# A 2,048-wide encoder layer on one core: token-tile order and fewer early gain rows at the opening, reordered gains and 128-column sums at the end

**Trace summary.** The page is one execution under the profiler, slowest core; times in us unless marked ns, Lnnn a source line. Parts: engine busy times, 40 slices in busy tenths (PEclk is TensorE's granted clock), DMA queues, the critical chain, the costliest instruction groups (busy, mean ns, idle before and its releaser), DMA issues.

```text
span 2396.5 us, 36486 instructions
## 1 busy us (share of the span) xinstructions
PE 2385.7 (100%) x16091; PEld 2349.8 (98%) x16091; DVE 1184.4 (49%) x928; ACT 818.0 (34%) x716; POOL 120.2 (5%) x58
## 2 busy tenths in 40 slices
PE   9999999999999999999999999999999999999999
PEld 8999999999999999999899899999999999999998
DVE  5444444444444446566685357444434444444445
ACT  5232323232323234353542434232323232233224
POOL 0000000000000001000000002000000000000000
PEclk9999999999999999999999999999999999999999
DMA  7444444444444444536353134444444444444442
GB/s 237 143 156 141 156 143 155 143 155 144 153 145 152 147 151 141 185 101 186 94 152 130 36 124 141 147 152 147 151 148 149 149 149 150 148 150 148 151 146 80
DMA packets 192456, 345.96 MB, mean 144 GB/s; under 512 B 10696, under 2 KB 33743, under 8 KB 192399
## 3 DMA queue, kind: packets, MB, share of 16 engines
q1 hardware_dynamic: 188784, 336.29, 43.4%
q0 software_dynamic: 2288, 7.60, 0.9%
q10 hardware_dynamic: 1326, 1.23, 0.2%
HBM read 339.45 MB, written 5.65 MB: 144 GB/s over the span
## 4 chain that ended last, share of the span: by engine, by line
PE 99%; DVE 0%; ACT 0%; DMA 0%; issue 0%; POOL 0%; ACTq 0%; DVEq 0%; POOLq 0%
PE ps L1427 31%; PE ps L1429 31%; PE ps L1428 31%; PE ps L1644 0%; PE ps L1691 0%; PE ps L1924 0%; PE ps L1532 0%; PE ps L1650 0%; PE ps L1871 0%; DVE work L1049 0%; PE ps L1831 0%; PE ps L1623 0%; PE ps L1839 0%; PE ps L1688 0%; PE ps L1836 0%; PE ps L1868 0%
## 5 line engine op out<-in xcount | busy, mean ns | idle before, releaser
L1427 PE MATMUL ps<-mov_hi,w_hi 128*128 128x320 f32 x3568 | 1108.2, 311 | 1.6 <-DVE w_lo L1127 1.2
L1429 PE MATMUL ps<-mov_hi,w_lo 128*128 128x320 f32 x3568 | 1103.3, 309 | 0.0
L1428 PE MATMUL ps<-mov_lo,w_hi 128*128 128x320 f32 x3568 | 1103.3, 309 | 0.0
L931 DVE TENSOR_TENSOR w_lo<-raw,w_hi 128x2048 fp32r<-128x2048 f32 x312 | 715.2, 2292 | 738.0 <-ACT w_hi L548 737.8
L548 ACT CAST w_hi<-raw 128x2048 fp32r<-128x2048 f32 x312 | 595.8, 1909 | 1417.3 <-PE ps L1429 1415.7
L1427 PEld LDWEIGHTS ps<-mov_hi,w_hi 128*128 128x128 f32 x3568 | 670.6, 188 | 4.2 <-issue 2.2
L1428 PEld LDWEIGHTS ps<-mov_lo,w_hi 128*128 128x128 f32 x3568 | 670.7, 188 | 0.4
L1429 PEld LDWEIGHTS ps<-mov_hi,w_lo 128*128 128x128 f32 x3568 | 670.4, 188 | 0.0
L1427 PE MATMUL ps<-h_hi,w_hi 128*128 128x320 f32 x1488 | 461.2, 310 | 0.0
L1428 PE MATMUL ps<-h_lo,w_hi 128*128 128x320 f32 x1488 | 461.1, 310 | 0.0
L1429 PE MATMUL ps<-h_hi,w_lo 128*128 128x320 f32 x1488 | 461.1, 310 | 0.0
(11 more groups left out here) (226 smaller groups left out, 764.3 us busy)
## 6 DMA issues: line engine op xcount, KB each, us to landing
raw<-in_ffn_w_up SPq DMA_DIRECT2D x88, 1024.0 KB, 5.1
raw<-in_ffn_w_down SPq DMA_DIRECT2D x88, 1024.0 KB, 5.0
raw<-in_ffn_w_gate SPq DMA_DIRECT2D x87, 1024.0 KB, 5.1
raw<-in_w_in SPq DMA_DIRECT2D x28, 1024.0 KB, 5.5
raw<-in_w_out SPq DMA_DIRECT2D x16, 1024.0 KB, 5.1
raw<-in_mla_w_uq SPq DMA_DIRECT2D x12, 256.0 KB, 4.2
raw<-in_w_in SPq DMA_DIRECT2D x4, 640.0 KB, 4.1
work<-in_x_prompt SPq DMA_DIRECT2D x8, 256.0 KB, 7.1
```

The source lines that it names most:

```text
L931: dve.tensor_tensor(w_lo[:, n % SPLIT_SLOTS, :], raw[:, n % RAW_SLOTS, :], w_hi[:, n % SPLIT_SLOTS, :].bitcast(F32), ALU.subtract).then_in ...
L1427: pe.matmul(out, w[0], x[0], start=first, stop=False)
L1428: pe.matmul(out, w[0], x[1], start=False, stop=False)
L1429: return pe.matmul(out, w[1], x[0], start=False, stop=last)
```

**Old kernel.**

| what | us |
|---|---|
| median of 3 runs (lowest, highest) | 2397.8 (2397.79, 2398.67) |
| the profiled execution, its time | 2398.37 |
| the profiled execution, its span | 2396.5 |
| TensorE busy, in 16,091 products | 2385.7 |
| VectorE busy | 1184.4 |
| ScalarE busy | 818.0 |
| DMA, mean over the span | 144 GB/s |

**Computes.**

```python
D_MODEL, D_FF = 2048, 5632

def _rmsnorm(x, g):
    xf = x.astype(jnp.float32)
    y = xf * lax.rsqrt(jnp.mean(xf * xf, axis=-1, keepdims=True) + EPS)
    return (y * g.astype(jnp.float32)).astype(x.dtype)

def _swiglu(x, w_gate, w_up, w_down):
    return (jax.nn.silu(x @ w_gate) * (x @ w_up)) @ w_down

# _trunk, one layer
x = x + 0.5 * _swiglu(_rmsnorm(x, ffn1_norm[l]), ffn1_w_gate[l], ffn1_w_up[l], ffn1_w_down[l])
y, st = _token_mix(_rmsnorm(x, mix_norm[l]), ...)   # differential and latent attention
x = x + y
x = x + 0.5 * _swiglu(_rmsnorm(x, ffn2_norm[l]), ffn2_w_gate[l], ffn2_w_up[l], ffn2_w_down[l])
...
y = _rmsnorm(x, final_norm)
```

**Change tried.** Opening: ScalarE's queue loads only the sixteen rows of the first norm; the other gains' rows and the lambdas move behind the first weight unit's landing in GpSimd's queue, and their transposes behind the spread of the first norm's factors in unit 3. x still comes by the same queue in the same order, but its first column block has one semaphore for each token tile, and TensorE transposes the block's four feature tiles token tile by token tile. The warm-up grows from ten to twelve products, six more stand behind the transposes, a small activation is placed ahead of ScalarE's first wait, ScalarE copies the first four tiles to `xT`, and unit 1 is made ready in four parts, as unit 0 was.

End: the order of drains, folds, squares and gains changes, the last four tiles are multiplied by the gain on VectorE, the first output job is transposed ahead of the sums, and the sums multiply by all 128 columns of `ones`.

```diff
 
             sp.dma_start(tab[:, 0:C_STACK], table[:, 0:C_STACK]).then_inc(id_in, 16)
             def x_load(q):
-                cols = slice(UC * q, UC * q + UC)
-                for t, (r0, rows) in enumerate(TOK):
-                    src = x_prompt[0, r0:r0 + rows, cols] if t < 2 else x_sample[0, :, cols]
-                    sp.dma_start(wk(X_TOK + t * D + UC * q, UC, slice(0, rows)), src).then_inc(x_in[q], 16)
+                for t in range(3):
+                    sp.dma_start(x_tokens(q, t), x_part(q, t)).then_inc(x_in[q] if q else x_first[t], 16)
             def ffn_loads(u0, gate, up, down):
                 if u0 == 0:
...
         @block.gpsimd
         def _(pool):
             pool.memset(ones[:, :], 1.0).then_inc(ones_set, 1)
+            pool.wait_ge(raw_in[0], 16)
             for c, v in enumerate((lq1, lq2, lk1, lk2)):
                 pool.dma_start(wk(S_LROWS, HALF, slice(c, c + 1)), v).then_inc(lam_in, 16)
+            for col, g, n in ((G_MIX, mix_norm[0], KT), (G_F2, ffn2_norm[0], KT), (G_FIN, final_norm, KT),
+                              (G_SUB, da_subln[0], 1), (G_Q, q_norm[0], 4), (G_KV, kv_norm[0], 2)):
+                pool.dma_start(wk(S_ROWS, P, slice(col, col + n)),
+                               g.rearrange("(j p) -> j p", p=P)).then_inc(gains_in, 16)
             def add_squares(e):
 
...
                     act.copy(h_hi[:, 0:4 * T], wk(F_H, 4 * T)).then_inc(h_hi_done, 1)
                 for j in range(8):
-                    next_hi(u0 + j)
+                    if f == 0 and j == 0:
+                        first_moving_hi(1)
+                        for k in range(UK):
+                            first_part_hi(1, k)
+                    else:
+                        next_hi(u0 + j)
                     if f == 1 and j == 0:
                         out_steps(3)
-                    if f == 0 and j < 3:
-                        first_moving_hi(j + 1)
-                        sum_x(j)
+                    if f == 0 and j == 1:
+                        first_moving_hi(2)
+                        sum_x(0)
+                        sum_x(1)
+                    if f == 0 and j == 2:
+                        sum_x(2)
+                        first_moving_hi(3)
                     if j == 2:
                         root(2) if f else x_roots()
                     if j == 4:
...
                 def tail_steps():
                     square_tile(0)
-                    gain_chunk(2)
+                    act.wait_ge(squared, 11)
+                    gain(8)
+                    gain(9)
                     square_tile(1)
-                    act.wait_ge(sq_tile, 2)
-                    gain(12)
-                    gain(13)
                     square_tile(2)
-                    act.wait_ge(sq_tile, 3)
-                    gain(14)
+                    gain(10)
+                    gain(11).then_inc(y_gained, 1)
                     square_tile(3)
-                    act.wait_ge(sq_tile, 4)
-                    gain(15).then_inc(y_gained, 1)
                 for q in range(4):
                     next_hi(u0 + FFN_UNITS - 4 + q)
...
                 moving_hi(2, q, G_F2)
 
-            for col, g, n in ((G_F1, ffn1_norm[0], KT), (G_MIX, mix_norm[0], KT), (G_F2, ffn2_norm[0], KT),
-                              (G_FIN, final_norm, KT), (G_SUB, da_subln[0], 1), (G_Q, q_norm[0], 4),
-                              (G_KV, kv_norm[0], 2)):
-                act.dma_start(wk(S_ROWS, P, slice(col, col + n)),
-                              g.rearrange("(j p) -> j p", p=P)).then_inc(gains_in, 16)
+            act.dma_start(wk(S_ROWS, P, slice(0, KT)),
+                          ffn1_norm[0].rearrange("(j p) -> j p", p=P)).then_inc(gains_first, 16)
             def x_tile_hi(j):
                 act.wait_ge(x_turned, j + 1)
                 act.activation(mov_hi[:, j, :], ps[:, x_bank(j), 0:T], ACT.Copy,
                                scale=gains[:, G_F1 + j:G_F1 + j + 1]).then_inc(x_hi, 1)
 
+            def first_part_hi(n, k):
+
+                if n == 1 and k == 0:
+                    act.wait_ge(raw_in[1], raw_value(1, 0))
+                cols = slice(UC * k, UC * k + UC)
+                act.copy(w_hi[:, n, cols], raw[:, n, cols]).then_inc(first_hi if k < UK - 1 else hi_done, 1)
+
             def first_moving_hi(q):
                 for j in range(4 * q, 4 * q + 4):
                     x_tile_hi(j)
...
                 act.wait_ge(x_mean, 1)
                 act.activation(xs[:, 3:6], xs[:, 0:3], ACT.Sqrt).then_inc(x_root, 1)
 
+            act.wait_ge(tok_set, 1)
+            act.activation(tok[:, 11:12], tok[:, 10:11], ACT.Copy, scale=tok[:, 9:10])
             act.wait_ge(gains_set, 1)
-            for k in range(UK):
+            x_tile_hi(0)
+            act.wait_ge(first_in[0], 16)
+            first_part_hi(0, 0)
+            for k in range(1, UK):
                 x_tile_hi(k)
                 act.wait_ge(first_in[k] if k < UK - 1 else raw_in[0], 16)
-                act.copy(w_hi[:, 0, UC * k:UC * k + UC],
-                         raw[:, 0, UC * k:UC * k + UC]).then_inc(first_hi if k < UK - 1 else hi_done, 1)
+                first_part_hi(0, k)
+            for k in range(UK):
+                act.wait_ge(x_lo, k + 1)
+                act.copy(xT[:, k, :], ps[:, x_bank(k), 0:T]).then_inc(x_copied, 1)
             ffn(0, 0, 0)
             def z_steps(z):
...
                                              ALU.mult, ALU.add).then_inc(drained, 1)
                 for j in range(8):
-                    next_lo(u0 + j)
+                    if f == 0 and j == 0:
+                        x_tiles_lo(1, between=lambda: [first_part_lo(1, k) for k in range(UK)])
+                    else:
+                        next_lo(u0 + j)
                     if f == 1 and j < 2:
                         moving_lo(2, 2 + j, G_F2)
-                    if f == 0 and j < 3:
+                    if f == 0 and j in (1, 2):
                         x_tiles_lo(j + 1)
                     if j == 2:
                         norm(2, 4 * ((g0 + 1) % 2)) if f else x_norm()
...
                                              ALU.mult, ALU.add).then_inc(y_tile, 1)
                 drain_last(0)
+                drain_last(1)
                 dve.wait_ge(squared, 11)
                 link(fold(F_SQ, F_SQ + 2 * T, 2 * T))
                 link(fold(F_SQ, F_SQ + T, T))
-                drain_last(1)
+                drain_last(2)
                 link(fold(F_ACC, F_SQ, T))
                 dve.wait_ge(sq_tile, 1)
                 link(fold(F_ACC, F_GS, T))
-                drain_last(2)
                 dve.wait_ge(sq_tile, 2)
                 fold(F_ACC, F_GS + T, T).then_inc(acc_ready, 1)
                 drain_last(3)
+                for m in range(4):
+                    dve.wait_ge(sq_tile, m + 1)
+                    last = dve.tensor_scalar(xT[:, 12 + m, :], xT[:, 12 + m, :], gains[:, G_FIN + 12 + m:G_FIN + 13 + m],
+                                             None, ALU.mult)
+                last.then_inc(y_last, 1)
             dve.memset(xs[:, :], 1.0)
             dve.memset(tok[:, :], 1.0).then_inc(tok_set, 1)
...
             def copy_x(j):
                 dve.tensor_copy(xT[:, j, :], ps[:, x_bank(j), 0:T]).then_inc(x_copied, 1)
 
-            def x_tiles_lo(q):
+            def x_tiles_lo(q, between=None):
                 for j in range(4 * q, 4 * q + 4):
                     x_tile_lo(j)
+                if between is not None:
+                    between()
+                for j in range(4 * q, 4 * q + 4):
                     copy_x(j)
+
+            def first_part_lo(n, k):
+
+                dve.wait_ge(first_hi if k < UK - 1 else hi_done, 3 * n + k + 1 if k < UK - 1 else n + 1)
+                cols = slice(UC * k, UC * k + UC)
+                dve.tensor_tensor(w_lo[:, n, cols], raw[:, n, cols], w_hi[:, n, cols].bitcast(F32),
+                                  ALU.subtract).then_inc(first_lo if k < UK - 1 else lo_done, 1)
             def x_norm():
 
...
             def x_spread_out():
                 dve.wait_ge(x_spread, 1)
                 dve.tensor_copy(rstd[:, :], ps[:, 4, 0:T]).then_inc(x_rstd, 1)
+                dve.wait_ge(gains_turned, 3)
+                dve.tensor_copy(gains[:, KT:G_ALL], ps[:, 5, KT:G_ALL]).then_inc(gains_set, 1)
+                dve.tensor_copy(lamin[:, 0:4], ps[0:HALF, 6, 0:4]).then_inc(gains_set, 1)
+                dve.wait_ge(gains_set, 3)
                 dve.wait_ge(x_rstd, 2)
             dve.wait_ge(gains_turned, 1)
-            dve.tensor_copy(gains[:, :], ps[:, 0, 0:G_ALL]).then_inc(gains_set, 1)
-            dve.tensor_copy(lamin[:, 0:4], ps[0:HALF, 0, 128:132]).then_inc(gains_set, 1)
+            dve.tensor_copy(gains[:, 0:KT], ps[:, 0, 0:KT]).then_inc(gains_set, 1)
             dve.wait_ge(gains_set, 1)
-            for k in range(UK):
+            x_tile_lo(0)
+            first_part_lo(0, 0)
+            for k in range(1, UK):
```

(96 more changed lines are left out.)

**Predicted.** TensorE is busy in nearly all of the span, so only the time before its first product and behind its last can change. Sum: -1.2 - 1.6 + 0.4 - 1.0 = -3.4 us, giving 2394.4 us, range 2391.8 to 2397.0.

**After the run.** The kernel needs nearly the same time, 0.13% less.

The changed kernel takes 2395.42 us, the median of 21 runs (2394.78 to 2397.91), against 2398.41 us before in 21 runs beside them (2397.79 to 2399.06): 3.0 us less, a ratio of 0.9987 with a 95% interval of 0.9981 to 0.9993. The profiled execution has a span of 2393.3 us against 2396.5 us, 3.2 us less, and TensorE is busy for 2382.7 us of it.

A forecast was written before the change was run, and what follows sets the result against it.

The forecast's parts named there:

- First product near 10.5 us, 1.2 us earlier: Opening: gain-row wait and table load leave the path, nine transposes at about 0.22 us precede the first operand; 1.2 us saved.
- The clock, 1.6 us: Opening, first products: with almost no TensorE gap, 16 products take 2.4 us at 0.148 us each, not 4.00; 1.6 us saved.
- The stream between the ends stays as it is: Between TensorE's first and last product: the stream was claimed unchanged, with no term in the sum.
- The deferred transposes, 0.4 us: Transposes put off from the opening: claimed to cost about 0.4 us.
- The end, 1.0 us less: Behind the last product: 128-column sums hold the clock, transposes finish 1 to 2 us sooner; stores limit the gain to 1.0 us.
- The rival, wide sums at 0.23 us a pass and a low clock,: Both ends: first product at 12.2 us, wide sums add 1.9 us, time about 2400.5 us; no chance of its own given.

**Why the prediction came out.**

It forecast 2394.4 us, 3.4 us less than the 2397.8 us of before; measured were 2395.42 us, 3.0 us less than the 2398.41 us of the kernel before in the runs beside it. The total was close, but its parts were not: by the traces the opening brought 3.4 us where the sum had 2.4 us, and the end cost 0.2 us where the sum had a gain of 1.0 us. That these two misses nearly cancel was luck.

**The main cause is the opening.** With the changed opening and the old end the kernel took 2395.12 us, with the old opening and the changed end 2398.80 us, against 2398.37 us before and 2395.42 us with both. The opening's gain is made where TensorE reaches the transposes of x's second column block, in the middle of the first weight unit: at 13.61 us instead of 17.26 us. In the traces with the changed opening the last product starts 2363.94 to 2364.00 us behind that point, so what is won or lost there reaches the end.

**First product near 10.5 us, 1.2 us earlier: right in kind, too small.** In the profiled execution it started at 8.91 us, 2.76 us earlier; in two other traces with the same opening at 9.99 and 9.82 us, 1.7 to 1.9 us earlier. The forecast had taken nine transposes at the 0.22 us of the old opening. They ran at the upper level of the clock: the twelve took 1.48 us, against 2.79 us before. The rest of the difference in the profiled execution is its warm-up, which ended at 5.47 us where the forecast had 6.5 us; in the two others it ended at 6.4 and 6.5 us. The load that ended the wait before, at 7.26 us, was read as that of a gain row; the trace names a lambda row. With the 1.28 us table load back in front of the first operand the kernel took 2396.25 us, 0.83 us more. With TensorE waiting for the lambda rows again it took 2396.33 us, 0.91 us more, with two of the eleven runs at 2398.95 us; in the one of these two that was traced, TensorE stood idle for 2.1 us behind its warm-up and the clock then read 0.50 until 14 us. The wait for the other gain rows was not put back alone. The Trainium skill, on its page "ScalarE: Activation LUTs", section "What ACT_TABLE_LOAD costs", puts a table load at about 1283 ns; the trace agrees, with 1.28 us.

**The clock, 1.6 us: right in kind, a little too small.** The 24 products from the first one to the second block's transposes took 3.6 us instead of 5.6 us (11.67 to 17.26 us before), 2.0 us less. With the warm-up cut to one product and none behind the transposes the first product started as early, at 8.93 us, but stepped by 0.267 us up to 13.06 us, and the kernel took 2396.75 us, 1.33 us more.

**Missing from the forecast: the next bound of the opening.** In the profiled execution x's second block lands at 13.36 us, and TensorE stood still for 1.1 us before it, from about 12.5 to 13.61 us. A first product more than some 3.6 us ahead of that point wins nothing further. In two other traces with this opening the block landed near 12.9 us, and kernels whose first product started at 9.82 and 9.99 us reached the block's transposes at 13.42 and 13.58 us, without a wait. So the early start of the profiled execution, some 1 us ahead of theirs, was lost again.

**The stream between the ends stays as it is: right, to 0.24 us, but not of itself.** With the old opening TensorE once reached the second block's transposes 0.43 us sooner (16.83 us), and the third weight unit still waited for its operands until 32.53 us, against 32.48 us before, so that the last product started no sooner. With the changed opening, which also makes unit 1 ready in four parts, gives the first copies to ScalarE and moves the sums of the squares, the products run through that place without a wait. No run took these parts out alone, so their share of the gain is not known.

**The deferred transposes, 0.4 us: right.** The transposes of the other gain rows and of the lambdas, which moved into unit 3, take 0.33 us there.

**The end, 1.0 us less: the step that failed.** The forecast was that sums of 128 columns hold the clock, that the transposes then finish 1 to 2 us sooner, and that the stores let 1.0 us of that through. The transposes did finish 1.7 us sooner behind the last product, and the clock stood at 1.00 where it had averaged 0.62. That the wide sums did this is not shown: with sums of one column the clock held too, behind the changed opening, in the old end and in the new one. And the stores let almost nothing through: from the issue of the first store the span goes on for 10.1 to 10.4 us in every trace, with late transposes and with early ones. In the old end the trace with the held clock is 0.30 us shorter behind the last product than the one with the low clock, against the forecast's 1.0 us. What sets the end in these traces is the first store's own start, and the wide sums delay it: by the chain of waits they take 2.66 us instead of 2.22 us, and 5.46 us instead of 5.06 us pass from the last product to the first store. With the sums put back to one column and the rest of the new end kept, this is 4.94 us and the kernel took 2394.99 us. The Trainium skill says on "DMA: Bandwidth & Descriptors", in its rules for kernel authors, that spreading transfers over several issuing engines brings no bandwidth, since they run on the same 16 DMA engines. The trace fits that: twelve stores from two queues held 0.96 to 0.99 of the engines from 2384 to 2392 us in the changed kernel; one queue alone was not tried.

**The rival, wide sums at 0.23 us a pass and a low clock,** with the first product at 12.2 us and the time at 2400.5 us, did not come about: the passes of the sums took 0.15 us each (2.66 us over 18), and the added passes behind the transposes ended ahead of the first product. A part of it was real, the sums' longer time on the end's path, with 0.4 us instead of 1.9 us.

**What to carry to other kernels.**

Time won ahead of a long stream reaches the end only as far as the next arrivals let it; look up when the second block of data lands, and when the operands of the next units are ready, before pricing an earlier first product. Where the last thing is a run of stores that fills the DMA engines, look first at the moment of the first store: here transposes that ended 1.7 us sooner behind the last product moved the end by 0.3 us at most, while 0.4 us on the path from the last product to that store went through. An idle gap behind a warm-up can undo its clock, as the traced run at 2398.96 us shows, so the waits that follow a warm-up are to be moved or filled together with it. And check a sum's parts against the trace even where its total came out.

**What the runs showed of the hardware.**

- The same 24 warm-up passes took 4.32, 4.47, 4.85, 5.38 and 5.49 us in five traces. In the three of them with the same opening (4.47, 5.38 and 5.49 us) the first product moved with the warm-up: 8.91, 9.82 and 9.99 us. The Trainium skill says on "TensorE: Matmul & The Clock Gate", section "What's actually happening", that the activity monitor runs free of the kernel's start and that the moment of the rise therefore varies. These durations agree that it varies; the cause itself no run here shows.
- At the start of a span the granted clock column can mislead: in the kernel with one warm-up product it reads 1.00 from 8 to 14 us, while the products step by 0.267 us, the 1.2 GHz level, up to 13.06 us. Early in a span the step from one product to the next is the better witness.
- One kernel had two times: with the lambda wait back, nine runs at about 2396.3 us and two at 2398.95 us, with the clock at 0.50 from 8 to 14 us in the one that was traced.
- Narrow sums do not always cost the clock: in the kernel before, it fell to 0.50 from 2385 to 2388 us; with the same end behind the new opening, and with one-column sums in the new end, it stayed at 1.00 up to 2388 us.
